# V gathered as sixteen rows of eight tokens and summed in 32-row strips on TensorE, and the second search placed later, in a decoder step with a product-key expert mixer

### Which function is being tuned?

```python
def peer(h, w_query, sub_keys, expert_u, expert_v):
    q = (ht @ w_query).reshape(T, PEER_HEADS, 2, DQ_HALF)
    s1 = jnp.einsum('thd,nd->thn', q[:, :, 0], sub_keys[0]).astype(jnp.float32)
    s2 = jnp.einsum('thd,nd->thn', q[:, :, 1], sub_keys[1]).astype(jnp.float32)
    v1, i1 = lax.top_k(s1, PEER_TOPK)
    v2, i2 = lax.top_k(s2, PEER_TOPK)
    ...
    top, pos = lax.top_k(cand, PEER_TOPK)
    idx = jnp.take_along_axis(cidx, pos, axis=-1)
    g = jax.nn.softmax(top, axis=-1).astype(h.dtype)
    ...
        u = jnp.take(expert_u, ib, axis=0)
        a = jnp.einsum('thkd,td->thk', u, xb)
        w = gb * jax.nn.gelu(a, approximate=False)
        vg = jnp.take(expert_v, ib, axis=0)
        return jnp.einsum('thk,thkd->td', w, vg)
...
    x = x + peer(rmsnorm(x, norm2_g), w_query, sub_keys, expert_u, expert_v)
...
    y_prompt = rmsnorm(xp, norm_f_g)
    y_sample = rmsnorm(xs, norm_f_g)
```

### What does the change do?

Every V tile now holds the sixteen experts of eight tokens in place of one expert of 128 tokens. For that the indices, and later the weights, of a block are turned: DVE widens them with a mask, PE multiplies them with another mask, and DVE reads the result. PE weighs every V tile: the weights are a matrix of 128 x 32, and the four quarters of the 2048 columns go to four strips of 32 rows of one bank, so that each bank holds the sums of 32 tokens. The sums begin with the residual rows, and the squares for the last norm are taken from the banks, with the four quarters added by a product with a mask on PE. The last token tile is normalized and stored in four parts, each as soon as its sums are complete. The row of the last norm is loaded as four quarters of 32 partitions each. The scores of the two halves of a head share one bank. The three parts of the second search come after the eighth, ninth and tenth dot products instead of the third, fifth and seventh.

```diff
+        weigher = [sb(f"weigher{s}", [P, TOPK, STRIP]) for s in range(2)]
+        own32 = sb_at("own32", [P, 4, STRIP], F32, at_xsT)
+        widened = [sb_at(f"widened{s}", [P, TS, TOPK], F32, at_act + (4 + 0) * size([P, D]) + s * size([P, P])) for s in range(2)]
...
-        gf_row = sb_at("gf_row", [P, D], F32, at_h2T + size([P, D]))
-        y_tok = x2_tok
+        gf_c = sb_at("gf_c", [P, 512], F32, at_raw)
+        y_junk = sb_at("y_junk", [P, 512], F32, at_raw + size([P, 512]))
+        mod32 = sb_at("mod32", [P, STRIP], F32, at_raw + 3 * size([P, 512]))
+        same32 = sb_at("same32", [P, 4, STRIP], F32, at_raw + 2 * size([P, 512]))
...
-        def on_pe(g, s):
-
-            return s % 2 == 0 if g < N_BLK - 1 else s in (0, 3, 6, 9, 12, 14)
-
-        LAST, CUT = (N_BLK - 1, TOPK - 1), 1536
-
-        ORDER = (0, 2, 1)
-
-        def sum_bank(t):
-
-            return 0 if t == 1 else 4
+        TILE_0, SAMPLES = [(0, j) for j in range(4)], [(2, 0)]
+        Y_ORDER = TILE_0 + SAMPLES + [(1, j) for j in range(4)]
+
+        def sum_bank(t, j):
+
+            return (4 + j, j, 4)[t]
+
+        def total_bank(t):
+
+            return 3 if t == 0 else 5
...
+        z_order = [("idx", 0), ("idx", 1)]
+        for g in range(1, N_BLK + 1):
+            z_order.append(("w", g - 1))
+            if g + 1 < N_BLK:
+                z_order.append(("idx", g + 1))
+
+        def nth_z(kind, b):
+
+            return z_order.index((kind, b))
+
+        def z_bank(kind, b):
+
+            return 3 if nth_z(kind, b) <= nth_z("w", PH) else 7
...
-            sp.dma_start(gf_row[:], norm_f_g.partition_broadcast(P)).then_inc(row_in, 16)
-            for nth, t in enumerate(ORDER):
-                if t == 1:
-                    break
+            for c in range(4):
+                sp.dma_start(gf_c[c * STRIP:(c + 1) * STRIP, :], norm_f_g[c * 512:(c + 1) * 512].partition_broadcast(STRIP)).then_inc(row_in, 16)
+            sp.wait_ge(conv_copy, 16)
+            yp = y_prompt.rearrange("b l d -> (b l) d")
+            ys = y_sample.rearrange("b s d -> (b s) d")
+            for nth, (t, j) in enumerate(Y_ORDER):
                 sp.wait_ge(y_ready, nth + 1)
-                out, src = ((y_prompt.rearrange("b (t p) d -> p (b t) d", p=P)[:, t, :], y_tok[:, t, :]) if t < 2
-                            else (y_sample.rearrange("b s d -> (b s) d"), y_tok[0:TS, 2, :]))
-                sp.dma_start(out, src).then_inc(y_out, 16)
-            sp.wait_ge(conv_copy, 16)
-            for half in range(2):
-                part = slice(half * (D // 2), (half + 1) * (D // 2))
-                sp.wait_ge(y_ready, 3 + half)
-                sp.dma_start(y_prompt.rearrange("b (t p) d -> p (b t) d", p=P)[:, 1, part], y_tok[:, 1, part]).then_inc(y_out, 16)
-            sp.wait_ge(y_out, 64)
+                rows = TS if t == 2 else STRIP
+                for c in range(4):
+                    row0 = 0 if t == 2 else t * P + j * STRIP
+                    out = (ys if t == 2 else yp)[row0:row0 + rows, c * 512:(c + 1) * 512]
+                    sp.dma_start(out, y_out_at[c * STRIP:c * STRIP + rows, t, j * 512:(j + 1) * 512]).then_inc(y_out, 16)
+            sp.wait_ge(y_out, 16 * 4 * N_SUM)
...
+                    if b == 1 and s == 0 or b > 1 and s == 0:
+                        pool.wait_ge(z_read, nth_z("idx", b - 1) + 1)
                     if b < N_BLK:
                         fetch(eu, U_, b, s, idx_all[:, b * TOPK + s:b * TOPK + s + 1])
                     if b > 0:
-                        fetch(ev, V_, b - 1, s, idx_all[:, (b - 1) * TOPK + s:(b - 1) * TOPK + s + 1])
+                        fetch(ev, V_, b - 1, s, idx_turned[:, (b - 1) % 3, s:s + 1])
...
-            def y_norm(t):
-                q, nth = P if t < 2 else TS, ORDER.index(t)
-                act.wait_ge(y_sum, 4 * nth + 4)
-                if nth:
-                    act.wait_ge(y_ss, nth)
-                a.activation(xn_tok[0:q, t % 2, :], y_tok[0:q, t, :], ACT.Square,
-                             accum_out=ssq[0:q, t:t + 1]).then_inc(y_ss, 1)
+            def y_squares(parts):
+
+                for t, j in parts:
+                    act.wait_ge(pe_used, eaten(V_, t * PH + PH - 1, 4 * j + 3) if t < 2 else eaten(VS_, 0, PH - 1))
+                    n = Y_ORDER.index((t, j))
+                    if n:
+                        act.wait_ge(y_ss, n)
+                    a.activation(y_junk[:], bank[sum_bank(t, j)][:], ACT.Square,
+                                 accum_out=y_sq[:, n:n + 1]).then_inc(y_ss, 1)
+
+            def y_roots(nth, parts):
+
+                n = Y_ORDER.index(parts[0])
                 act.wait_ge(y_mean, nth + 1)
-                a.activation(root[0:q, t:t + 1], mean_sq[0:q, t:t + 1], ACT.Sqrt).then_inc(y_root, 1)
-
-            n_diag = 0
+                a.activation(y_rt[:, n:n + len(parts)], y_ms[:, n:n + len(parts)], ACT.Sqrt).then_inc(y_root, 1)
...
-                act.wait_ge(w_ready, b)
-                for s in range(TOPK):
-                    if not on_pe(b - 1, s) and (b - 1, s) != LAST:
-                        continue
-                    if n_diag >= N_DIAG:
-                        act.wait_ge(pe_used, diag_free[n_diag - N_DIAG])
-                    col = (b - 1) * TOPK + s
-                    a.activation(diag[n_diag % N_DIAG][:], ident[:], ACT.Copy,
-                                 scale=w_all[:, col:col + 1]).then_inc(diag_ready, 1)
-                    n_diag += 1
...
-            def weigh(b, s):
-
-                k, t = ring_slot(V_, b, s), b // PH
-                dve.wait_ge(ring_in[k], landed(V_, b, s))
-                if eaten(V_, b, s) > 1:
-                    dve.wait_ge(dve_used, eaten(V_, b, s) - 1)
-                mine = slice(0, D if (b, s) != LAST else CUT)
-                v.scalar_tensor_tensor(out=y_tok[:, t, mine], in0=ring[k][:, mine], scalar=w_all[:, b * TOPK + s:b * TOPK + s + 1],
-                                       in1=y_tok[:, t, mine], op0=ALU.mult, op1=ALU.add).then_inc(dve_used, 1)
+            def widen(kind, b, src):
+
+                n = nth_z(kind, b)
+                v.tensor_tensor(widened[n % 2][:], src.unsqueeze(1).broadcast_to([P, TS, TOPK]),
+                                mod8[:].unsqueeze(2).broadcast_to([P, TS, TOPK]), ALU.mult).then_inc(widened_ready, 1)
+
+            def turned_idx(b):
+
+                n = nth_z("idx", b)
+                dve.wait_ge(z_mm, n + 1)
+                if b >= 3:
+                    dve.wait_ge(pe_used, eaten(V_, b - 3, TOPK - 1))
+                v.tensor_copy(idx_turned[:, b % 3, :], bank[z_bank("idx", b)][:, 0:TOPK]).then_inc(z_read, 1)
+
+            def turned_w(b):
+
+                n = nth_z("w", b)
+                dve.wait_ge(z_mm, n + 1)
+                if b >= 2:
+                    dve.wait_ge(pe_used, eaten(V_, b - 2, TOPK - 1))
+                shape = [P, 4, 4, STRIP]
+                v.tensor_tensor(weigher[b % 2][:].rearrange("p (a b) c -> p a b c", a=4),
+                                bank[z_bank("w", b)][:, 0:TOPK].rearrange("p (a b) -> p a b", a=4).unsqueeze(3).broadcast_to(shape),
+                                own32[:].unsqueeze(1).broadcast_to(shape), ALU.mult).then_inc(z_read, 1)
 
             def weights_of(b):
                 blk = slice(b * TOPK, (b + 1) * TOPK)
                 dve.wait_ge(gelu_done, b + 1)
                 v.tensor_tensor(w_all[:, blk], w_all[:, blk], g_all[:, blk], ALU.mult).then_inc(w_ready, 1)
                 dve.wait_ge(w_ready, b + 1)
+                widen("w", b, w_all[:, blk])
...
+            def y_means(nth, parts):
+
+                n = Y_ORDER.index(parts[0])
+                dve.wait_ge(y_total, nth + 1)
+                v.tensor_scalar(y_ms[:, n:n + len(parts)], bank[total_bank(parts[0][0])][:, 32 + n:32 + n + len(parts)],
+                                1.0 / D, EPS, ALU.mult, ALU.add).then_inc(y_mean, 1)
+
+            def y_scale(nth, parts):
+
+                n = Y_ORDER.index(parts[0])
+                if nth == 0:
+                    dve.wait_ge(row_in, 16 + 64)
                 dve.wait_ge(y_root, nth + 1)
-                v.reciprocal(rstd[0:q, t:t + 1], root[0:q, t:t + 1]).then_inc(y_rstd, 1)
+                v.reciprocal(y_rs[:, n:n + len(parts)], y_rt[:, n:n + len(parts)]).then_inc(y_rstd, 1)
                 dve.wait_ge(y_rstd, nth + 1)
-                v.scalar_tensor_tensor(out=y_tok[0:q, t, :], in0=y_tok[0:q, t, :], scalar=rstd[0:q, t:t + 1],
-                                       in1=gf_row[0:q, :], op0=ALU.mult, op1=ALU.mult).then_inc(y_ready, 1)
+                for x, (t, j) in enumerate(parts):
+                    v.scalar_tensor_tensor(out=y_out_at[:, t, j * 512:(j + 1) * 512], in0=bank[sum_bank(t, j)][:],
+                                           scalar=y_rs[:, n + x:n + x + 1], in1=gf_c[:], op0=ALU.mult,
+                                           op1=ALU.mult).then_inc(y_ready, 1)
...
```

(189 more changed lines are left out.)

97 lines of the change are left out of this document (39 added, 58 removed).

### Where does the old version spend its time?

The page is one execution under the profiler, slowest core; times in us unless marked ns, Lnnn a source line. Parts: engine busy times, 40 slices in busy tenths (PEclk is TensorE's granted clock), DMA queues, the critical chain, the costliest instruction groups (busy, mean ns, idle before and its releaser), DMA issues.

```text
span 2310.3 us, 24016 instructions
## 1 busy us (share of the span) xinstructions
PE 1790.9 (78%) x9239; PEld 1275.8 (55%) x9239; DVE 1603.8 (69%) x2046; ACT 597.4 (26%) x897; POOL 937.3 (41%) x736
## 2 busy tenths in 40 slices
PE   8999999999999999958776665656545456756565
PEld 8999999999999999835443222222212122122222
DVE  5544556646555554497787888789788887688766
ACT  5333555545545544410110000001000010010001
POOL 2000110110111101257575656657676665566653
PEclk9999999999999999979897777777777777877778
DMA  9876877887878776699999999999999999999997
GB/s 249 212 191 200 231 228 244 246 246 211 255 211 253 218 226 203 236 418 423 423 427 427 427 427 427 427 427 402 427 428 427 427 427 427 428 418 426 427 427 328
DMA packets 433958, 781.58 MB, mean 338 GB/s; under 512 B 39104, under 2 KB 353368, under 8 KB 365736
## 3 DMA queue, kind: packets, MB, share of 16 engines
q0 software_dynamic: 89424, 597.80, 62.0%
q1 hardware_dynamic: 342800, 179.97, 27.7%
q10 hardware_dynamic: 1624, 2.31, 0.3%
HBM read 756.74 MB, written 23.35 MB: 338 GB/s over the span
## 4 chain that ended last, share of the span: by engine, by line
PE 51%; DMA 30%; POOL 8%; DVE 7%; issue 3%; ACT 0%; DVEq 0%; SPq 0%; POOLq 0%; ACTq 0%
DMA ring<-in_expert_v,idx_all 26%; PE bank L1732 12%; PE bank L1733 12%; PE bank L1734 12%; PE bank L1909 10%; POOL ring L709 8%; DVE ring L1489 2%; DMA ring<-in_expert_v,idx_s 2%; DVE x_tok L1508 1%; PE bank L1888 1%; DMA ring<-in_expert_u,idx_all 1%; PE bank L1844 1%; PE bank L1931 1%; PE bank L1825 1%; DMA ring<-in_expert_u,idx_s 1%
## 5 line engine op out<-in xcount | busy, mean ns | idle before, releaser
L1909 PE MATMUL bank<-ring,diag 128*128 128x512 f32 x1008 | 679.4, 837 | 473.9 <-DMA ring<-in_expert_v,idx_all 392.2
L1909 PEld LDWEIGHTS bank<-ring,diag 128*128 128x128 f32 x1008 | 263.1, 274 | 879.2 <-issue 790.1
L1489 DVE CUSTOM_DVE_ANT_0 ring<-ring,xn_tok 128x2048 f32<-128x2048 f32 x256 | 583.7, 2290 | 213.3 <-DMA ring<-in_expert_u,idx_all 207.9
L1732 PE MATMUL bank<-act_hi,w_hi 128*128 128x264 f32 x2272 | 654.4, 288 | 3.0 <-DVE w_lo L1089 3.0
L1733 PE MATMUL bank<-act_lo,w_hi 128*128 128x264 f32 x2272 | 645.2, 284 | 0.0
L1734 PE MATMUL bank<-act_hi,w_lo 128*128 128x264 f32 x2272 | 645.1, 284 | 0.0
L1089 DVE TENSOR_TENSOR w_lo<-raw,w_hi 128x2048 fp32r<-128x2048 f32 x142 | 325.6, 2293 | 318.9 <-ACT w_hi L742 318.2
L709 POOL DMA_INDIRECT ring<-in_expert_u,idx_all x256 | 425.0, 1660 | 271.2 <-DVE w_all L1489 86.9
L709 POOL DMA_INDIRECT ring<-in_expert_v,idx_all x256 | 380.7, 1487 | 278.0 <-PE bank L1909 210.9
L1732 PEld LDWEIGHTS bank<-act_hi,w_hi 128*128 128x128 f32 x2272 | 429.2, 189 | 22.2 <-issue 18.6
L1733 PEld LDWEIGHTS bank<-act_lo,w_hi 128*128 128x128 f32 x2272 | 429.4, 189 | 1.7 <-issue 1.7
(11 more groups left out here) (314 smaller groups left out, 1142.8 us busy)
## 6 DMA issues: line engine op xcount, KB each, us to landing
raw<-in_w_in SPq DMA_DIRECT2D x129, 1024.0 KB, 6.8
s_ring<-in_state_gla POOLq DMA_DIRECT2D x64, 256.0 KB, 5.8
out<-s_ring POOLq DMA_DIRECT2D x64, 256.0 KB, 5.8
raw<-in_w_out SPq DMA_DIRECT2D x16, 1024.0 KB, 5.9
wq<-in_w_query SPq DMA_DIRECT2D x8, 2048.0 KB, 24.7
v_row<-v_samples POOLq DMA_DIRECT2D x32, 256.0 KB, 6.0
ring<-in_expert_u,idx_all POOLq DMA_INDIRECT x256, 13.7
ring<-in_expert_v,idx_all POOLq DMA_INDIRECT x256, 13.7
```

The lines of the kernel that those rows point to most:

```text
L1489: v.tensor_tensor_reduce(ring[k][:], ring[k][:], xn_tok[:, b // PH, :], 1.0, 0.0, ALU.mult, ALU.add, w_all[:, b * TOPK + s:b * TOPK + s + ...
L1732: mm(out, hi_, act_hi[:, k, :], start=(k == 0), stop=False)
L1909: ins = mm(bank[sum_bank(t) + j][:], diag[nth % N_DIAG][:], ring[k][:, j * 512:(j + 1) * 512], start=first, stop=stop)
```

### How long did it take before?

| what | value |
|---|---|
| median of 3 runs | 2310.61 us (2310.39 to 2311.14) |
| the profiled execution | 2312.01 us, span 2310.3 us |
| PE busy | 1790.9 us (78%) |
| DVE busy | 1603.8 us (69%) |
| POOL busy | 937.3 us (41%) |
| ACT busy | 597.4 us (26%) |
| DMA | 781.58 MB, mean 338 GB/s |
| gathers (software queue) | 597.80 MB, 62.0% of 16 engines' span |

### What happened to the run time?

The kernel needs nearly the same time, 0.19% less.

The kernel after takes 2306.03 us (median of 16 runs, 2304.47 to 2307.86), the kernel before 2310.94 us in the same comparison: a ratio of 0.9981, 95% interval 0.9974 to 0.9987, so 4.9 us faster. The span of the profiled execution goes from 2310.3 to 2304.7 us.

The account below looks back on a forecast made before the run. Gathers at 427 GB/s were taken to bind the kernel. From 2310.6 us, dips took off 2.8 and 1, the norm row 1.8, the tail 0.5; later search and waits added 1: 2305.5 us, range 2300 to 2311.

Parts of the forecast that it names:

- The bound: Gather stage from about 980 us: 528 gathers of 1.05 MB bind at 422 to 427 GB/s, and this floor stays.
- PE has room: PE weighing all 256 V tiles: near 1.1 us each in strips, 2.2 at half clock, while a pair takes 4.92 us.
- The strongest way to the other side: PE strips don't overlap at the lower clock: 6.7 us per 4.92 us pair, end near 2770 us; slower had 0.08.
- the full-width form: PE weighing V tiles in full-width passes: eight of 837 ns in sequence, 6.7 us, too much for a 4.92 us pair.
- The end: Tail after the last V: loses wide scaling (2.48 us) and adds, gains a product and four stores; 0.5 us saved.
- The dips: DMA rate dips while gathers run: 2.8 us back from the 422 GB/s stretch, about 1 us from smaller ones.
- new waits: Waits for turned weights at each block's start: with the later second search, may cost about 1 us.
- the later search: Second selection's search moved later: with the waits for turned weights, may cost about 1 us.
- the one forecast: DVE's load, 254 us busy of 300 where the rate dips to 422 GB/s; some 19 us relieved in each block.
- The bytes: Load of the norm's row: 0.26 MB in place of 1.05 MB, 1.8 us of DMA saved.

### Why was the prediction right in its time and wrong in its terms?

**The main cause.** Most of the gain comes at the end, since the last token tile is normalized and stored in four parts, three of them while gathers still run: from the landing of the last V tile to the end the kernel before took 11.7 us, the kernel after 8.0 us. With that tile normalized at once, and everything else of the change kept, the kernel was 3.5 us slower, and the same stretch took 12.7 us. In the four other variants that kept the four parts it took 7.1 to 8.2 us. These 3.7 us are the larger share of the 5.6 us between the two profiled executions (4.9 us between the medians); the rest is that the gathers end 1.9 us sooner.

**The time.** 2305.5 us was predicted, with 2300 to 2311, and 2306.03 us was measured, 4.9 us (0.21%) faster. The direction, to which the prediction gave 0.55, held: the interval of the ratio, 0.9974 to 0.9987, lies below 1. But the sum came out by terms that missed in opposite directions, so that it came so near is in part luck.

**The bound: right.** The prediction said that the gathers bind at 427 GB/s. PE busy fell by 201 us, DVE's by 284 us and POOL's by 190 us, and the time by 5 us. Loading 1.05 MB more in that stage made the kernel 2.25 us slower, against 2.46 us at 427 GB/s.

**PE has room: right.** It was estimated that a V tile in strips takes 1.1 us at full clock, 2.2 at half. The trace has 1.07 us for eight passes where the granted clock was 1.00 and 1.93 us where it was 0.50, which is 1.2 of 2.4 GHz. From 980 to 2290 us PE was busy for 617 us (813 us before) at a mean granted clock of 0.59 (0.78 before). That cost nothing while the gathers ran, since a U and a V tile arrive only every 4.9 us; on the last V tile, with nothing behind it, the lower clock cost 0.9 us. The Trainium skill, TensorE: Matmul & The Clock Gate, Part 3: Packing small matmuls — row/col tiling, states that matmuls in different 32-column groups of the array run at the same time, with 2.38 times measured for three. Here eight passes in four groups took 1.07 us where eight passes over the full width took 3.67 us at full clock in the kernel before (at 2284 us), which agrees that they overlap. The strongest way to the other side, strips that don't overlap, did not happen. One reading behind these steps was wrong: 837 ns, the mean of a full-width pass, was taken as the price of passes in sequence, 6.7 us for a V tile, but these passes overlap. 1008 of them share 679.4 us, 0.67 us each, so the prediction priced both the full-width form and that way to the other side too high. At full clock the 3.67 us would fit into the 4.9 us of a pair; whether full-width passes would have done was not run.

**The end: mis-sized, the step that failed most.** The prediction counted 0.5 us, holding that the saved adds and scaling are eaten by four stores of 0.74 us each. It was 3.7 us. The four small stores were issued in 1.73 us together, 0.43 us each; from the last scaling to the end it is 3.4 us after and 3.2 us before (2307.14 to 2310.3). The other half was read too short. These two lines of the kernel before are its four adds and its last square:

```profile
2300.54 2.48 DVE L1533 TENSOR_TENSOR x_tok<-bank,x_tok 128x512 f32<-128x512 f32 x4
...
2303.12 0.61 ACT L1069 ACTIVATE xn_tok<-x_tok 128x512 f32<-128x512 f32 x1
```

After the last V had landed, DVE's and PE's shares and the four adds ran on until 2303.02 us, 4.4 us, where the strips take 1.98 us; and the scaling took 2.48 us where the last part takes 0.75. What lies between the two, the last square, the total and the root, hardly differs: 1.6 us before and 1.8 us after.

**The dips: gross right, net too high.** It was forecast that 3.8 us come back from dips of the DMA rate and that new waits, with the later search, cost about 1 us, 2.8 net. Summed over windows of 10 us from 980 to 2290 us, the kernel before lost 7.0 us against 427 GB/s and the kernel after 5.7 us: 1.2 us net. The two deep dips at 1580 and 2040 us, 4.6 us, did go. For the one at 1580 us the cause was the one forecast: with eight passes put back on DVE in that block it came back (385 and 378 GB/s), though the time rose by only 0.6 us, within its interval. The one at 2040 us was not tested. But new ones came, near 1230, 1670, 2110 and 2190 us, 3.0 us. At nearly every block's start the first V tile waits in the ring for its turned weights, and the gather issue stands some 6 us or more; yet the rate dips at few of them. Reading these weights one dot product sooner removed the dip at 2190 us (426 GB/s), which stands in every profiled kernel that reads them late. The dips at 1670 and 2110 us went too, but they come and go without that edit, and that at 1230 us stayed, so the cause of these three is open. The time moved by only 0.5 us, within what the runs scatter, so the worth of those waits in time stays open as well.

**The bytes: right.** 1.8 us were counted for the row of the norm. The whole execution moved 0.65 MB less, which is 1.5 us: 0.78 MB less of plain loads, 0.13 MB more of instructions. What the prediction did not have is the other side: the first two parts' stores, 0.52 MB, now go before the last V has landed and take 1.2 us of DMA from the gathers. They cost less there than behind it, where storing the whole tile at once made the stretch from the last scaling to the end 2.9 us longer.

**The later search: the wrong sign.** It was counted as part of a cost. It is needed. With the search back in its old place, and the rest of the change kept, the kernel takes 7.9 us more, 3.0 us more than the kernel before. The trace of that variant shows the wait. PE turns the first indices ahead of the second head's query. It stands 2.7 us until ACT has copied the first head's scores out of the bank that this product takes (`sc_ready` in `turn_z`), and then needs 16.1 us for the query in place of 14.4: from 970 to 975 us, with that pause in it, the granted clock was 0.68, where the kernel before, with PE busy throughout, had 1.00. So the scores come at 990.4 us in place of 985.3; DVE, with the search behind the third dot product, waits for them from 972.3 us, and the gathers run dry. From 990 to 1060 us the rate loses 9.0 us against 427 GB/s (down to 293 GB/s), where the kernel after loses 1.2. Yet moving the search alone, in the kernel before, changed nothing (ratio 0.9999, 0.9990 to 1.0008). So it is no gain by itself; it takes away a loss that the rest of the change would bring. That the turning brings it is read from the trace; no run takes that wait of PE out alone.

The terms for the earlier end of the gathers are then 1.5 us of bytes and 1.2 us of dips, less 1.2 us of earlier stores, and 1.0 us by which the first gather was issued sooner (956.57 against 957.55 us), 2.5 us in all where 1.9 was seen. In the eight executions that were profiled the gathers started between 955.55 and 957.55 us; the two without the change are the latest, 956.96 and 957.55 us, but the six with it spread over 1.2 us, so part of this sum may be scatter.

### What carries over to other kernels?

In a stage that the DMA binds, look first for what can be taken from the tail into it: work that is complete for a quarter of the rows can be normalized and stored while the last transfers run, if the sums are laid out so that a group of rows finishes early. Split the tail from the landing of the last transfer to the end, step by step, on both sides, before giving it a number. And where a change makes one value come later, look for an engine that works in order and will stand in front of it: moving that wait behind other work was worth 7.9 us here, more than the gain of the whole change.

### What was not expected of the hardware?

- The issue of a gather on POOL took less time when DVE had less to do: a mean of 1660 ns (U) and 1487 ns (V) before, 1195 and 1232 ns after, with the same instructions. Next to busy DVE single ones took long, as this one of the kernel before shows beside its neighbours:

```profile
1579.13 0.94 POOL L709 DMA_INDIRECT ring<-in_expert_v,idx_all  x1 [0.30 <-issue]
1583.63 7.22 POOL L709 DMA_INDIRECT ring<-in_expert_u,idx_all  x1 [3.56 <-DVE w_all L1489]
1591.16 0.94 POOL L709 DMA_INDIRECT ring<-in_expert_v,idx_all  x1 [0.30 <-issue]
```

  DVE was busy for 9.90 of 10 us from 1580 to 1590 us; with eight DVE passes put into that block of the kernel after, the gather issued there took 5.03 us. Spans on POOL are rough, so this is a hint at how DVE's load reaches the DMA rate, not a proof.
- Four stores of 32 partitions cost about as much at the end as two of 128: 3.4 us against 3.2 us from the last scaling to the end.
